# Running the front of a hybrid layer in two token groups, with the expert items in one block per head

**Trace summary.** How to read it: one execution, slowest core, us unless ns; L and a number is a source line. 1 busy time by engine, 2 the same in 40 slices (tenths; PEclk the granted TensorE clock), 3 DMA queues, 4 the chain that set the end, 5 groups by cost and what they waited for, 6 DMA issues and landing times. The chain is left out here.

```text
span 5319.7 us, 35009 instructions
## 1 busy us (share of the span) xinstructions
PE 2322.2 (44%) x12099; PEld 1829.1 (34%) x12099; DVE 3336.2 (63%) x3914; ACT 440.2 (8%) x844; POOL 2715.0 (51%) x1556
## 2 busy tenths in 40 slices
PE   6999989779999977484604203000000000000000
PEld 5777777667777766473302101000000000000000
DVE  2344343411111112576899999989889998899897
ACT  1122221211211110000000000000000000000000
POOL 1121122122243220164566566658888878888786
PEclk7999999989999978796756556555555555555555
DMA  3121111031222116698999989889999999999998
GB/s 96 32 63 45 44 41 41 9 88 52 61 79 67 52 51 206 216 372 321 336 357 379 362 360 367 358 329 418 406 413 420 420 401 420 413 420 420 394 420 324
DMA packets 420533, 1339.91 MB, mean 252 GB/s; under 512 B 31860, under 2 KB 270912, under 8 KB 277312
## 3 DMA queue, kind: packets, MB, share of 16 engines
q0 software_dynamic: 171136, 1177.91, 54.9%
q1 hardware_dynamic: 249296, 160.80, 10.8%
HBM read 1314.72 MB, written 23.85 MB: 252 GB/s over the span
## 5 line engine op out<-in xcount | busy, mean ns | idle before, releaser
L1510 DVE SCALAR_TENSOR_TENSOR ex_y<-ex_ring,ex_wt,ex_y 128x2048 f32<-128x2048 f32 x539 | 1266.2, 2349 | 86.5 <-DMA ex_ring<-in_peer_v_dram,idx_all 72.3
L1497 DVE CUSTOM_DVE_ANT_0 ex_ring<-ex_ring,ex_xi 128x2048 f32<-128x2048 f32 x544 | 1243.8, 2288 | 81.8 <-DMA ex_ring<-in_peer_u_dram,idx_all 32.3
L1444 POOL DMA_INDIRECT ex_ring<-in_peer_v_dram,idx_all x512 | 1055.8, 2062 | 369.9 <-DVE ex_hid L1497 217.8
L1444 POOL DMA_INDIRECT ex_ring<-in_peer_u_dram,idx_all x512 | 1033.5, 2019 | 412.3 <-DVE ex_y L1510 179.3
L449 PE MATMUL fox_pj<-xnT,fox_w 128*128 128x256 f32 (+1 forms) x2048 | 557.1, 430 | 18.1 <-DMA fox_w<-in_w_in_dram 18.1
L449 PE MATMUL gdn_pj<-xnT,gdn_w 128*128 128x256 f32 (+1 forms) x2048 | 529.8, 408 | 21.6 <-DMA gdn_w<-in_w_in_dram 11.5
L449 PEld LDWEIGHTS fox_pj<-xnT,fox_w 128*128 128x128 f32 x2048 | 411.4, 206 | 111.3 <-DMA fox_w<-in_w_in_dram 18.2
L449 PEld LDWEIGHTS gdn_pj<-xnT,gdn_w 128*128 128x128 f32 x2048 | 383.4, 195 | 97.9 <-DMA gdn_w<-in_w_in_dram 11.8
L1310 POOL DMA_INDIRECT fox_kc<-in_cache_k_dram,fox_idx x128 | 123.5, 965 | 480.4 <-DVE fox_idxf L1238 443.8
L1758 PE MATMUL route_b_ps<-skT,route_b_q 128*128 128x128 f32 (+1 forms) x128 | 32.2, 415 | 611.2 <-ACT route_b_q L1771 611.2
L1758 PEld LDWEIGHTS route_b_ps<-skT,route_b_q 128*128 128x128 f32 (+1 forms) x128 | 23.2, 264 | 622.3 <-ACT route_b_q L1771 615.9
(11 more groups left out here) (398 smaller groups left out, 3452.4 us busy)
## 6 DMA issues: line engine op xcount, KB each, us to landing
gdn_w<-in_w_in_dram SPq DMA_DIRECT2D x32, 1024.0 KB, 7.3
fox_w<-in_w_in_dram SPq DMA_DIRECT2D x32, 1024.0 KB, 6.4
out_a_w<-in_w_out_dram SPq DMA_DIRECT2D x8, 2048.0 KB, 9.0
route_a_w<-in_peer_w_query_dram SPq DMA_DIRECT2D x16, 1024.0 KB, 6.0
out_b_w<-in_w_out_dram SPq DMA_DIRECT2D x8, 2048.0 KB, 31.2
route_b_w<-in_peer_w_query_dram SPq DMA_DIRECT2D x16, 1024.0 KB, 20.5
ex_ring<-in_peer_u_dram,idx_all POOLq DMA_INDIRECT x512, 13.3
ex_ring<-in_peer_v_dram,idx_all POOLq DMA_INDIRECT x512, 13.2
```

Of the source, the lines that this page charges most:

```text
L1444: pool.indirect_dma_start(self.ring[:, i % RING, :], None, self.tables[which], bass.IndirectOffsetOnAxis(ap=self.index(s, g, k), axis=0)). ...
L1497: nc.vector.tensor_tensor_reduce(ring, ring, self.xi[:], 1.0, 0.0, ALU.mult, ALU.add, self.hid[:, g % 2, k:k + 1]).then_inc(self.sem["cons ...
L1510: nc.vector.scalar_tensor_tensor(y, ring, wt, y, ALU.mult, ALU.add).then_inc(self.sem["consumed"], 1)
```

**Timings so far.**

- time, median of 3 runs: 5341.08 us (5330.65 to 5343.3)
- profiled execution: 5321.39 us, span 5319.7 us
- busy in the span: PE 2322.2 us (44%), DVE 3336.2 us (63%), POOL 2715.0 us (51%), ACT 440.2 us (8%)
- DMA: 1339.91 MB, of it 1177.91 MB in the software queue (the gathers), mean 252 GB/s
- first expert gather issued: 2191.3 us
- group b: first and last maximum over its scores: 2582.2 us, 3474.1 us
- PE busy in 40 slices, tenths: 6999989779999977484604203000000000000000
- DMA busy in 40 slices, tenths: 3121111031222116698999989889999999999998

**Computes.**

```python
xn   = rmsnorm(h, norm_mix) ; p = xn @ w_in                 # q|k|v of both head groups, gates
GDN  : 8 heads of 128; short convolution of 4 rows, silu, l2norm of q and k
       S_t = exp(g_t)(I - beta_t k_t k_t^T) S_{t-1} + beta_t k_t v_t^T ; o_t = S_t^T q_t    # state runs over the tokens
       triangular_solve of a chunk; out = RMSNorm_head(o) * silu(z)
FoX  : 8 heads of 128; softmax(q k^T / sqrt(128) + sums of log f) v, causal;
       samples also see 256 cached keys; out = RMSNorm_head(o) * sigmoid(og)
h    = h + concat(GDN, FoX) @ w_out
x    = rmsnorm(h, norm_ffn)
PEER : per token and each of 8 heads: top 16 of 16384 experts by product keys (routing), then
       hid = gelu(sum_d x * expert_u[idx]);  y = sum_k gate*hid * expert_v[idx]
h    = h + y
also returned: keys, values, log f, last GDN states, last convolution rows
```

**Patch.** All stages up to the routing run twice: first on 240 packed tokens (32 samples, 16 meta and 192 prompt tokens, in tiles of 112 and 128 rows), then on the other 320 prompt tokens (tiles of 128, 128 and 64). The GDN states, the last three convolution rows and the FoX keys and values of the first group are kept for the second, the latter two by way of DRAM. All weights are loaded in both runs. A projection step is one matrix product of 240 or 320 columns instead of two of 256 and 304. The expert items of the first group start after its routing, so that the second run has them beside its GDN and FoX heads: 144 items in the GDN stage and 144 in the FoX stage, taken by VectorE in one block of 18 behind the last instruction of each head (`points` only counts). The ring has six buffers instead of seven. Loops over heads are unrolled. In GDN the decay masks become matrix products that add a large negative number, GpSimd's masking goes, and beta is applied by ScalarE and VectorE elsewhere; sums of squares come from ScalarE's accumulator.

```diff
+FIRST = Group("a", 0, (0, 112, 240), 0)
+LATER = Group("b", 240, (0, 128, 256, 320), 2)
...
-            norm_and_gates(nc, ins, outs, mem, scr)
-            gdn_heads(nc, ins, outs, mem)
-            fox_heads(nc, ins, outs, mem, scr)
-        token_rows(nc, ins, outs, mem, scr, Group("a", FIRST), None, (0, 0, 0))
...
+            front(nc, ins, outs, mem, scr, FIRST, None, NONE)
         stream = Stream(nc, ctx, ins, outs, mem, scr)
-        token_rows(nc, ins, outs, mem, scr, Group("b", LATER), stream, OVERLAP)
+        front(nc, ins, outs, mem, scr, LATER, stream, OVERLAP)
         rest_of_experts(nc, stream)
...
+def front(nc, ins, outs, mem, scr, group, stream, quotas):
...
+            norm_and_gates(nc, ins, outs, mem, scr, group, stream, quotas["norm"])
+            gdn_heads(nc, ins, outs, mem, group, stream, quotas["gdn"])
+            fox_heads(nc, ins, outs, mem, scr, group, stream, quotas["fox"])
...
+            mix_out(nc, ins, mem, group, stream, quotas["out"])
...
+            ffn_norm(nc, ins, outs, mem, scr, group, stream, quotas["ffn"])
+        route(nc, ins, mem, group, stream, quotas["route"])
...
-OVERLAP = (64, 16, 336)
-RING = 7
+OVERLAP = {"norm": 12, "gdn": 144, "fox": 144, "out": 48, "ffn": 8, "route": 48}
+RING = 6
...
     for k in range(*steps):
-        for a, b, at in ((0, NP // 2, 0), (NP // 2, NPK, BANK)):
-            last = nc.tensor.matmul(pj[r][:, at:at + b - a], w[:, s, k, :], xnT[:, k, a:b], start=(k == 0), stop=(k == KT - 1))
+        last = nc.tensor.matmul(pj[r][:, 0:cols], w[:, s, k, :], xnT[:, k, :], start=(k == 0), stop=(k == KT - 1))
...
# gdn_heads, VectorE, end of a head
-                nc.vector.scalar_tensor_tensor(mixT[:, ds(h, 1), :].squeeze(1), R2[:, 0:NY], vecs[:, V_GO:V_GO + 1], B.gz[:],
+                nc.vector.scalar_tensor_tensor(mixT[:, h, :], R2[:, 0:N], vecs[:, V_GO:V_GO + 1], B.gz[:],
                                                ALU.mult, ALU.mult).then_inc(sem["turn_done"], 1)
                 order.close()
-
-            with dve.Fori(0, HEADS) as h:
+                share.take(dve, n * POINTS)
+
+            for h in range(HEADS):
                 attend(h)
...
# fox_heads, VectorE, end of a head
                                                B.gz[:], ALU.mult, ALU.mult).then_inc(sem["turn_done"], 1)
                 order.close()
-
-            with dve.Fori(0, HEADS) as h:
+                share.take(dve, n * POINTS)
+
+            for h in range(HEADS):
                 attend(h)
...
# gdn_heads, the levels of the triangular inverse
                 for l in range(1, LV + 1):
+                    dve.wait_ge(sem["QT_done"], h * LV + l)
+                    nc.vector.tensor_tensor(B.QT[:], tiles(R1), cst("levels", l * P, (l + 1) * P).unsqueeze(1)
+                                            .to_broadcast([P, T, P]), ALU.mult).then_inc(sem["QT_masked"], 1)
+                    next(points)
                     dve.wait_ge(sem["YT_done"], h * LV + l)
+                    nc.vector.tensor_tensor(wide(B.XT), wide(B.XT), R1[:, 0:TW], ALU.subtract).then_inc(sem["XT_ready"], 1)
...
```

More of the change, by code:

```diff
@@ L28 @@
 U32 = mybir.dt.uint32
-ds = bass.ds
 P = 128
@@ L61, with __init__, prompt_rows, seq_rows @@
 LEVELS = (1, 2, 4, 8, 16, 32, 64)
+class Group:
+    def __init__(self, tag, base, edges, slot):
+        self.tag, self.base, self.slot = tag, base, slot
+        self.tiles = list(zip(edges[:-1], edges[1:]))
+        self.rows = [b - a for a, b in self.tiles]
+        self.n, self.cols, self.wide = len(self.tiles), edges[-1], len(self.tiles) * P
+        self.samples = base == 0
+        self.seq = base - NS
+        self.own = slice(slot, slot + self.n)
+    def prompt_rows(self, i):
+        a, b = self.tiles[i]
+        skip = T0 if self.samples and i == 0 else 0
+        first = self.base + a + skip - T0
+        return slice(skip, b - a), slice(first, first + b - a - skip)
+    def seq_rows(self, i):
+        a, b = self.tiles[i]
+        skip = NS if self.samples and i == 0 else 0
+        first = self.seq + a + skip
+        return slice(skip, b - a), slice(first, first + b - a - skip)
+FIRST = Group("a", 0, (0, 112, 240), 0)
+LATER = Group("b", 240, (0, 128, 256, 320), 2)
+KA = FIRST.cols - NS
+EDGES = [0] + [FIRST.tiles[i][1] - NS for i in range(FIRST.n)] + [LATER.seq + b for _, b in LATER.tiles]
 def constant_parts():
@@ L75, in constant_parts @@
         "after": np.concatenate(after, 1),
-        "levels": np.concatenate(levels, 1),
+        "not_upto": np.concatenate([np.where(m, 0.0, NEG) for m in upto[:2]], 1),
+        "not_after": np.concatenate([np.where(m, 0.0, NEG) for m in after[:2]], 1),
+        "levels": np.concatenate(levels[:1] + [m.T for m in levels[1:]], 1),
         "ident": row == col,
@@ new lines, in build @@
+        keep(ctx, "vecs", [P, V_END])
+        keep(ctx, "skT", [P, 2, KEYS])
+        keep(ctx, "idx_all", [P, SLOTS, HEADS, TOPK], I32)
+        keep(ctx, "gate_all", [P, SLOTS, HEADS, TOPK])
+        for name in ("g_all", "beta_all", "logf_all"):
+            keep(ctx, name, [P, SLOTS, HEADS])
+        keep(ctx, "logf0", [P, HEADS])
+        keep(ctx, "taps_all", [P, CONV, 3, HEADS])
+        keep(ctx, "S_kept", [P, HEADS, HD])
+        keep(ctx, "raw_kept", [P, HEADS, 3, CONV - 1])
+        with ExitStack() as first:
+            keep(first, "logf_past", [P, PAGES, HEADS])
+            keep(first, "page_rows", [P, PAGES])
+            front(nc, ins, outs, mem, scr, FIRST, None, NONE)
@@ new lines, in _ @@
+            if stream:
+                stream.spread(sp, FIRST)
+            sp.wait_ge(sem["logf_ready"], 1)
+            if samples:
+                sp.dma_start(outs["logf_sample"][0].rearrange("b q h -> (b q) h"), logf_all[0:NS, 0, :]
+                             ).then_inc(sem["stored"], 16)
+            for i in range(T):
+                rows, at = group.seq_rows(i)
+                sp.dma_start(outs["logf_prompt"][0, 0, at, :], logf_all[rows, group.slot + i, :]).then_inc(sem["stored"], 16)
@@ L337, in _ @@
+            for i in range(T):
+                r = group.rows[i]
+                a, b = group.tiles[i]
+                dve.wait_ge(sem["x_root"], i + 1)
+                nc.vector.reciprocal(rs[0:r, i:i + 1], rt[0:r, i:i + 1]).then_inc(sem["x_scaled"], 1)
+                dve.wait_ge(sem["x_scaled"], 2 * i + 1)
+                nc.vector.tensor_scalar(x[0:r, i % 2, :], x[0:r, i % 2, :], rs[0:r, i:i + 1], None, ALU.mult
                                         ).then_inc(sem["x_scaled"], 1)
                 for g in range(4):
-                    dve.wait_ge(sem["x_turned"], 4 * t + g + 1)
+                    dve.wait_ge(sem["x_turned"], 4 * i + g + 1)
@@ L343, in _ @@
                                             ALU.mult).then_inc(sem["x_evac"], 1)
+                share.take(dve, i + 1)
             dve.wait_ge(sem["narrow_done"], 1)
             dve.wait_ge(sem["zeroed"], 1)
-            nc.vector.tensor_copy(narrow[0:T0, MX, :], nar[0:T0, MX, 0:24]).then_inc(sem["narrow_copied"], 1)
-            nc.vector.tensor_copy(narrow[:, 0:PT, :], nar[:, 0:PT, 0:24]).then_inc(sem["narrow_copied"], 1)
-            dve.wait_ge(sem["narrow_copied"], 2)
+            for i in range(T):
+                r = group.rows[i]
+                nc.vector.tensor_copy(narrow[0:r, i, :], nar[0:r, i, 0:24]).then_inc(sem["narrow_copied"], 1)
@@ L517, in cols, with tcst, mask, sample_raw @@
     def cols(tile_cols, width=P):
-        return tile_cols[:].unsqueeze(2).to_broadcast([P, NT, width])
+        return tile_cols[:].unsqueeze(2).to_broadcast([P, T, width])
+    def tcst(name, i):
+        return cst(name, (block0 + i) * P, (block0 + i + 1) * P)
+    def mask(name):
+        return cst(name, 0, 2 * P) if samples else cst(name, P, 2 * P).unsqueeze(1).to_broadcast([P, T, P])
+    def sample_raw(s):
+        return B.raw[:, s, 0:SR].rearrange("p (b j) -> p b j", b=NB)
+    def tile_pieces(a):
+        if gap == 0:
+            return [(slice(0, N), slice(0, N))]
+        r = group.rows[0]
+        return [(slice(0, r), slice(0, r)), (slice(r, N), slice(P, P + N - r))]
+    def state_in(h, t):
+        if t == 0:
+            return mem["S_kept"][:, h, :]
+        return B.S[:, t - 1, :]
+    def state_out(h, t):
+        if samples and t == T - 1:
+            return mem["S_kept"][:, h, :]
+        return B.S[:, t, :]
     with ctx:
@@ L560, in attend @@
-                nc.tensor.matmul(R1[:, NP:TW], ones, B.gU[:, MX, :], start=True, stop=True).then_inc(sem["upto_done"], 1)
-                pe.wait_ge(sem["decayT_exp"], n)
-                for t in range(NT):
-                    last = nc.tensor.matmul(R2[:, t * P:(t + 1) * P], B.gU[:, t, :], tcst("after", t), start=True, stop=True)
+                if samples:
+                    pe.wait_ge(sem["history_in"], n * 16)
+                    for s in range(3):
+                        last = nc.tensor.transpose(R1[:, 32 * s:32 * s + 24], B.hist[:, s, :], ident[0:24, 0:24])
```

(225 more changed lines are left out.)

1225 lines of the change are left out of this document (594 added, 631 removed).

**Outcome.** Run time went up by 7.7%.

The changed kernel takes 5748.23 us (median of 4 runs, 5745.06 to 5760.62) against 5340.12 us (median of 4 runs): 1.0772 of the time before, 95% interval 1.0750 to 1.0793. It is slower by 408 us.

What follows compares the result with a forecast made beforehand. Before, TensorE was taken to bound the front and gathers the time from 2.19 ms on. First run 1515 us, second 2490 and remaining items 1725 made about 5730, lowered to 5620 us for possible chain overlap; range 5380 to 5860.

Steps and rivals of the forecast that it cites:

- the sum behind the forecast: Whole kernel: 1515 us for the first run, 2490 us for the second and 1725 us for the remaining items, together about 5730 us.
- The start of the gathers: End of the first run: 105 us norm, 1080 heads, 310 output, norm and routing, 20 between stages, sum 1515 us.
- The block: Second run's heads: VectorE takes 18 items in 42 us, TensorE has only leftover projection, then starts cold, put at 2 us.
- The heads without items: GDN and FoX heads: 67 and 68 us in the first run, 79 and 59 us in the second.
- A level of the triangular inverse: Serial chain of a head: a level, 5.34 us before, was put at 3 to 4 us.
- Sixteen heads of the second run: GDN and FoX stages of the second run: 8 x (79 + 59 + 2 x 44) = 1808 us.
- The other stages of the second run: Second run outside its heads: 125 us for the norm and starts, 555 us for the rest.
- The end: After the second run, with 404 items done: the other 684 items at 2.52 us take 1725 us.
- The strongest way to be faster: Heads stay bound by TensorE at 47 us plus the block, chains hidden under projections: about 5190 us; faster had chance 0.12.
- A reading that was too simple: Kernel before, from 2.19 ms on: the gathers bound it, 317 items in 800 us, 2.52 us each, DMA at 1.00.

**Why the prediction was right.**

The forecast was 5620 us with a range of 5380 to 5860 us, and slower with a chance of 0.86. 5748 us lie in the range; the sum behind the forecast, 5730 us, was nearer than the forecast, which was taken 110 us lower for overlap that might not have been counted. There was some in the heads of the second run, and other terms took it back.

**The main cause.** Running the front twice costs more than the earlier start gives back. With 116 items beside the stages in both, one passage took 5414 us and two took 5878 us: 464 us more. Of these, 458 us stand ahead of the last gates of the second group (written at 2887.7 and 3345.9 us), and the heads alone make 415 us of them: without items, a GDN and a FoX head of both runs take 275.9 us, against 224.0 us for a pair before, eight times. The two kernels also differ in the other edits (the GDN masks and beta, six ring buffers for seven, unrolled loops), whose part no run separates. (The kernel before has 300 items more beside its output and routing stages, which is worth 84 us: 5414 us against 5330.) That could be won back only by the 288 items under the second run's heads, which cost 733 us at the end. In one block behind each head they cost 598 us, so the kernel wins 130 us and ends at 5748 us: 464 + 84 - 130 is 418 us. These are differences of measured times, so the sum must close; the 10 us to the 408 measured are the kernel before, 5330 us beside one run and 5340 us beside the other. In portions inside the heads they cost 320 us and the kernel ended at 5483 us, 2.8% over the time before. So 265 of the 408 us are the block, and the remaining 143 us are the second passage and the 300 items fewer beside the output and routing stages, less what items in portions return.

**The start of the gathers** was forecast at 1515 us and came at 1539 us (2191 us before).

**The block** was forecast as 42 us of VectorE in which TensorE has only the projection left over. The trace shows this in the GDN heads: TensorE ends the projection after 7 us and then waits 38.5 us for VectorE. The term was 44 us a head; with the items taken away, the heads became 40.1 us (GDN) and 28.6 us (FoX) shorter. The FoX size was well off. At the start of some FoX heads ScalarE stands until VectorE has finished an expert group whose gelu it must apply. During a block of a FoX head TensorE still does 10 to 12 us of projection left over and, where ScalarE isn't held by such a gelu, also the sums of squares and the third segment, another 10 us. A FoX head without items is all but bound by TensorE (91% busy), so this work should come off the head: TensorE's waits for ScalarE's squares and VectorE's keys are 25.6 us a head ((76.6 + 102.5) / 7), where it waits 38.9 us in a GDN head. That is argued from the waits; no run takes it apart. Whether a gelu holds ScalarE doesn't decide a head's length: the four heads with such a wait have periods of 81.5, 93.3, 93.8 and 87.5 us, the three others 93.4, 90.6 and 80.5 us. Moving ScalarE's gelu wait behind these steps made 5748 us into 5744 us, within the spread, since TensorE then waits for VectorE's normalized keys.

**The heads without items** were put at 67 and 68 us in the first run and measured 74.2 and 66.1 us; at 79 and 59 us in the second and measured 75.6 and 60.0 us. Four heads together: 273 us forecast, 275.9 us measured, against 224.0 us for one pair before. The sizes held, the reason only in part: I took the chain for the limit, but TensorE is busy 85% (GDN) and 91% (FoX) of the second run without items. Without items under the heads it works 231 us over both runs for a pair of heads where it worked 204.5 us before (the busy times of seven heads, divided by seven). The projections are 136 us of this before and 144 us after (their groups on the pages, divided by eight heads): it is the work outside them that isn't halved with the columns. A level of the triangular inverse was put at 3 to 4 us and took 3.56 us.

**What was mis-sized, and cancelled.** Sixteen heads of the second run: 1808 us forecast, 1634 us measured, 174 us less, nearly all of it the block. The other stages of the second run: 680 us forecast, 770 us measured (2404.6 - 1634.4), 90 us more. By the same reckoning these stages took 715 us in the kernel without items under the heads, so 55 of the 90 us come with the blocks. A block behind the last head of a stage costs more than one between two heads, as TensorE gets the next stage's weights only after it: it waits 64.1 us for those of FoX and 81.5 us for those of the output projection, against 10.1 and 19.2 us without items. The end: 684 items at 2.52 us were 1725 us, and it took 1800 us, 75 us more. The price was misread: of the 317 instructions that GpSimd issued in 800 us three are no gathers, so an item took 2.55 us there, and in the changed kernel 2.60 us (308 in 800 us), which makes 1777 us. The other 24 us lie outside such a stretch, which alone I had priced. With 24 us more at the start that is 15 us in all: the sum came so near by luck, from errors on both sides.

**The strongest way to be faster**, heads bound by TensorE at 47 us plus the block (5190 us), failed on its first number: TensorE alone works 64 us (GDN) and 55 us (FoX) for a head of the second run. Its time doesn't follow from the terms either: 47 us for the heads of both runs, in the same sum, gives about 5050 us, for those of the second run alone about 5380 us.

**A reading that was too simple.** The gathers were said to bound the kernel before from 2.19 ms on. From 2560 to 3543 us it was VectorE that was fullest, 96% busy, with DMA at 0.92; only the stretch after that is the gathers'.

**What to carry to other kernels.**

Starting a stream earlier by splitting the work ahead of it pays only if the second passage costs less than the stream's items save under it. Measure the passage without items first: here it cost 464 us, and the 288 items saved 733 - 598 = 135 us in blocks and 733 - 320 = 413 us in portions. In this kernel the work that VectorE did beside a serial chain was cheaper in small portions, in the chain's waits: the same 288 items cost 2.08 us each behind the heads and 1.11 us inside them. Price an item by what the stage grows with it, not by its own 2.3 us.

**What the runs showed of the hardware.**

The granted TensorE clock over the second run's GDN heads was 0.92 without items, 0.84 with items in portions and 0.78 with blocks. The same two products that open a head took 0.81 us without items, where TensorE came to them from the projection, and 1.62 us after 38.5 us of idling in a block:

```profile
1966.37 0.81 PE L668 MATMUL gdn_b_R<-gdn_b_gU,const 128*128 128x384 f32 x2
...
2004.54 1.62 PE L668 MATMUL gdn_b_R<-gdn_b_gU,const 128*128 128x384 f32 x2 [38.53 <-DVE gdn_b_gU L906]
```

The granted clock was 1.00 in the 6 us from the first row on, which is 2.4 GHz, and 0.50 in the 5.5 us from the second row on, which is 1.2 GHz. The Trainium skill (TensorE: Matmul & The Clock Gate, "What's actually happening") says that the array's clock is gated by how busy TensorE has been recently; the trace agrees with this. Here it is a small thing: from that product to the head's first projection step it was 7.4 us after a block and 5.9 us without one, and TensorE's busy time over the heads of the second run was 2.1 us (GDN) and 3.5 us (FoX) a head longer with blocks than without items.
